# Hybrid decoder step on one core: the experts' loop on TensorE begins with its three counts and the former expert's turns

## The chip, the core and the metric

The kernel runs on one core of a Trainium2 chip. The metric is the device time of one execution in microseconds (us); the kernel before has a median of 1293.07 us over three runs (1290.18 to 1297.4).

## The reference

One layer of a hybrid decoder is computed for a prompt of 256 tokens and 8 samples of 8 tokens, 320 tokens in all, width 1024, in float32. The first part is adaLN, an input projection, retention and mLSTM heads and an output projection. The second part, which takes about three quarters of the time, is a mixture of experts:

```
logits = (x @ w_router + b_router)
top_vals, top_idx = lax.top_k(logits, 4)          # 4 of 32 experts for each token
gates = softmax(top_vals)
hu = xe @ w_up[e] + b_up[e]                       # 1024 -> 2048, for the tokens of expert e
gate = minimum(hu[:, :1024], 7.0)
lin = clip(hu[:, 1024:], -7.0, 7.0)
glu = gate * sigmoid(1.702 * gate)
y = ((lin + 1.0) * glu) @ w_down[e] + b_down[e]   # 1024 -> 1024
out = sum over the 4 experts of a token of gates * y
```

Every expert's weights are read: 8 MB of w_up and 4 MB of w_down for each of the 32 experts, about 403 MB.

## The kernel before

The code is written by hand, engine by engine, with semaphores; nothing is placed by a scheduler. Each engine has one program. SyncE (SP) issues the weights: w_up of an expert comes in four pieces of 2 MB, w_down in four of 1 MB, each piece with one fixed place in SBUF. `load_ups` (L435) waits until TensorE has done its last product from a piece before it loads the next expert's piece over it; `load_downs` (L440) does the same. So a late TensorE delays the transfers.

TensorE runs the experts in a loop of 32 turns, `expert(e)`. One turn has these steps: `down(e - 2)` (L1077 the bias, L1095 the products), from the third turn on; `up(e)` (L1049, L1053); `gather(e + 1)` (L1009), which picks the next expert's tokens by 72 small products with a one-hot matrix P and a three-part bfloat16 copy of the activations; `scatter(e, 0)` and `scatter(e, 1)` (L1105), which add a former expert's result to its tokens, from the third turn on; `turn_activations` (L1059), transposes of the activated hidden rows; `turn_weights` (L1113), transposes of the weighted one-hot matrix; and `scatter(e, 2)`. In the first two turns there is nothing to scatter, and `fill` (L518) multiplies a constant into a bank that nobody reads, 14 products in the first turn and 3 in the second.

The number of tokens of an expert is only known on the chip. `by_size` (L303 to L312) reads a count and branches to one of four copies of the code, for 32, 64, 96 or 128 slots. `count_at` and `count_two_back` (L1210, L1206) load a count from SBUF into a register (a TENSOR_LOAD with register operations around it); they run on TensorE's sequencer, the part of the engine that also takes the branches and hands products to the array. Rows of the profile call the sequencer PEldq. In order of the tokens the first experts have 96, 32, 32 and 96 slots; this is read from the forms of the products.

Ahead of the loop stands `gather_first` (L997): the same 72 products for the first expert, in nine groups of 8, each group behind the part of the activations that it reads. The last group, of the third part and third tile, waits for VectorE's last L2107. Behind it TensorE waits for `counts_ready` (L1212), which VectorE gave earlier. The results go through PSUM to `xg` by one copy on ScalarE (L1570) and one on VectorE (L2282), and `up(0)` waits for both (`xg_ready`).

CLEARED is the number by which VectorE raises the semaphore `added` before the loop; all waits on `added` count from it.

## Time and profile before

| what | value |
|---|---|
| median of three runs | 1293.07 us |
| the profiled execution | 1288.86 us, its span 1287.1 us |
[...]
| TensorE matmul busy | 1158.1 us, 90% |
| DMA over the span | 467.36 MB, mean 363 GB/s |
| DMA from 446 to 1255 us | 425 GB/s, share 1.01 |

### The profile page before, as it was taken

To read this page: it belongs to the slowest core of one execution; us is meant where nothing else is said; L and a number is where in the kernel's file an instruction comes from. 1 tells how busy PE (TensorE), PEld (TensorE's weight loads), DVE (VectorE), ACT (ScalarE), POOL (GpSimd) and SP (SyncE) were. 2 spreads that over 40 slices of the span, in tenths; PEclk is the share of its full clock that TensorE was granted. 3 is DMA by queue.
4 is the path that set the end of the run, shared out by engine and by line. 5 is a ranking of instruction groups with operands and counts; after the bars stand their busy time and mean duration, and the time that the engine had idled before them with its cause. 6 is when DMAs were issued, how large, how long until landed. Compare 5 with 4: busy or idle time off the path is not lost.

```text
span 1287.1 us, 23335 instructions
## 1 busy us (share of the span) xinstructions
PE 1158.1 (90%) x8688; PEld 567.6 (44%) x8691; DVE 376.0 (29%) x819; ACT 182.4 (14%) x357; POOL 71.1 (6%) x178
## 2 busy tenths in 40 slices
PE   5999999997889999998999998999777988888887
PEld 4655447544334445443455444444322334343332
DVE  0164214847211221331222122132211221221226
ACT  3112232213001100111101100010100000011001
POOL 1010000531000000000000000000000000000001
PEclk9999999998989999999999999999988999998999
DMA  9944635883689999999999999999999999999993
GB/s 367 362 157 170 243 132 197 254 319 139 257 339 407 397 427 424 428 425 427 427 425 427 424 425 426 425 410 427 426 427 427 426 426 427 424 425 426 427 425 150
DMA packets 62481, 467.36 MB, mean 363 GB/s; under 512 B 6538, under 2 KB 24910, under 8 KB 26730
## 3 DMA queue, kind: packets, MB, share of 16 engines
q1 hardware_dynamic: 59770, 461.86, 87.3%
q10 hardware_dynamic: 2288, 4.37, 1.1%
q0 software_dynamic: 384, 0.59, 0.2%
q8 instruction: 28, 0.46, 0.1%
q14 instruction: 11, 0.09, 0.0%
HBM read 459.78 MB, written 6.42 MB: 362 GB/s over the span
## 4 chain that ended last, share of the span: by engine, by line
PE 57%; DMA 36%; DVE 3%; issue 2%; ACT 1%; POOL 0%; SPq 0%; ACTq 0%; POOLq 0%; DVEq 0%
DMA mem<-in_w_up 34%; PE psum L1049 20%; PE psum L1095 9%; PE psum L681 6%; PE psum L1105 5%; PE psum L662 3%; PE psum L1009 3%; PE psum L868 2%; DMA mem<-in_mod_chunks 2%; PE psum L685 2%; PE psum L537 1%; PE psum L872 1%; PE psum L1113 1%; PE psum L1059 1%; PE psum L1053 1%
## 5 line engine op out<-in xcount | busy, mean ns | idle before, releaser
L1049 PE MATMUL psum<-mem 128*32 128x512 f32 (+2 forms) x2432 | 397.0, 622 | 77.7 <-DMA mem<-in_w_up 69.4
L1049 PEld LDWEIGHTS psum<-mem 128*32 128x32 f32 (+2 forms) x2432 | 136.0, 123 | 331.0 <-issue 192.9
L1095 PE MATMUL psum<-mem 128*32 128x512 f32 (+3 forms) x1024 | 208.6, 595 | 0.0
L2190 DVE TENSOR_SCALAR mem<-psum 128x256 f32<-128x256 f32 (+3 forms) x32 | 19.2, 602 | 545.0 <-PE psum L1053 545.0
L1105 PE MATMUL psum<-mem 128*128 128x512 f32 x360 | 143.1, 608 | 3.3 <-DVE mem L2191 2.2
L1095 PEld LDWEIGHTS psum<-mem 128*32 128x32 f32 (+3 forms) x1024 | 94.2, 128 | 87.8 <-issue 59.9
L2223 DVE TENSOR_TENSOR mem<-mem,psum 128x1024 f32<-128x1024 f32 (+1 forms) x90 | 94.1, 1045 | 94.4 <-PE psum L1105 94.4
L681 PE MATMUL psum<-mem 128*128 128x512 f32 x192 | 84.2, 595 | 0.0
L1498 ACT ACTIVATE mem<-mem 128x256 f32<-128x256 f32 (+3 forms) x32 | 17.9, 561 | 451.5 <-DVE mem L2190 451.5
L1009 PEld LDWEIGHTS psum<-mem 128*128 128x128 bf16 x2232 | 73.3, 98 | 18.1 <-issue 17.9
L1009 PE MATMUL psum<-mem 128*128 128x64 bf16 (+1 forms) x2232 | 77.0, 195 | 0.0
L1105 PEld LDWEIGHTS psum<-mem 128*128 128x128 f32 x360 | 49.0, 171 | 52.0 <-issue 47.5
L1718 POOL CAST mem<-mem 128x128 bf16 (+1 forms) x33 | 10.9, 330 | 937.7 <-PE psum L1095 894.1
L681 PEld LDWEIGHTS psum<-mem 128*128 128x128 f32 x192 | 36.0, 190 | 43.7 <-issue 43.6
L2161 DVE TENSOR_SCALAR mem<-mem 128x128 bf16<-128x128 f32 (+1 forms) x99 | 22.2, 281 | 69.3 <-issue 69.2
L1514 ACT COPY mem<-psum 128x256 f32<-128x256 f32 (+2 forms) x29 | 14.1, 485 | 183.9 <-PE psum L1095 183.9
L662 PE MATMUL psum<-mem 128*128 128x320 f32 x128 | 36.7, 448 | 2.0 <-DVE mem L1778 2.0
L1248 ACT COPY mem<-psum 128x320 f32<-128x320 f32 (+9 forms) x65 | 25.0, 395 | 95.1 <-PE psum L681 68.1
L1520 ACT COPY mem<-psum 128x320 f32<-128x320 f32 x32 | 13.7, 428 | 155.0 <-PE psum L1105 148.2
L537 PE MATMUL psum<-mem 128*32 128x128 f32 x768 | 25.1, 286 | 7.4 <-DMA mem<-in_mod_chunks 6.5
L662 PEld LDWEIGHTS psum<-mem 128*128 128x128 f32 x128 | 25.0, 196 | 13.1 <-DMA mem<-in_in_chunks 2.1
L1531 ACT COPY mem<-psum 128x1024 f32<-128x1024 f32 x30 | 30.5, 1018 | 0.0
(276 smaller groups left out, 799.6 us busy)
## 6 DMA issues: line engine op xcount, KB each, us to landing
mem<-in_w_up SPq DMA_DIRECT2D x128, 2048.0 KB, 22.0
mem<-in_w_down SPq DMA_DIRECT2D x128, 1024.0 KB, 16.0
mem<-in_mod_chunks SPq DMA_DIRECT2D x12, 2048.0 KB, 12.5
mem<-in_in_chunks SPq DMA_DIRECT2D x8, 2048.0 KB, 10.1
mem<-in_out_chunks SPq DMA_DIRECT2D x2, 2048.0 KB, 9.9
mem<-in_x_prompt ACTq DMA_DIRECT2D x2, 1024.0 KB, 7.1
mem<-in_state_ret SPq DMA_DIRECT2D x4, 512.0 KB, 8.7
mem<-in_state_mlstm_c SPq DMA_DIRECT2D x4, 512.0 KB, 7.8
```

The lines of the kernel that those rows point to most:

```text
L537: last = pe.matmul(psum[32 * t:32 * t + 32, bank, 0:128], cT[:, k, :], w[:, k, 128 * t:128 * t + 128], start=(k == 0), stop=False)
L662: last = pe.matmul(psum[:, q % BANKS, 0:NTOK], w[:, k, 128 * m:128 * m + 128], hT[:, k, :], start=(k == 0), stop=(k == KD - 1))
L681: last = pe.matmul(psum[:, q % BANKS, :], hT[:, k, tok(t)], w[:, k, :], start=(k == 0), stop=(k == KD - 1))
L685: last = pe.matmul(psum[64 * u:64 * u + 64, q % BANKS, 0:256], hT[:, k, tok(t)], w[:, k, 256 * u:256 * u + 256], start=(k == 0), stop=(k = ...
L868: last = pe.matmul(psum[:, 6 + u, :], hT[:, k, tok(t)], w[:, k, :], start=(k == 0), stop=(k == KD - 1))
L1009: last = pe.matmul(psum[:, 4 + k // 4, 128 * (k % 4):128 * (k % 4) + slots], h2p[:, part, t, dealt(k)], P[:, t, 0:slots], start=(part == 0 ...
L1049: last = pe.matmul(out, xg[:, 2 * c + h, cols], moving, start=(c + h == 0), stop=False)
L1095: last[c] = pe.matmul(psum[slots * q:slots * q + slots, first + u, :], turned, place(c, 2, D)[:, piece % 2, 512 * u:512 * u + 512], start= ...
L1105: last = pe.matmul(out, G[:, tok(t)], yd[:, u, :], start=True, stop=True)
L1248: act.copy(*pairs[-1]).then_inc(S("evacuated"), 1)
L1531: act.copy(yd.rearrange("p u n -> p (u n)"), flat(6, D)).then_inc(S("y_copied"), 1)
L2223: TT(v, v, src, ALU.add).then_inc(S("added"), 1)
```

## The change

Three things move in TensorE's program, and no other engine's work changes, apart from the number CLEARED by which VectorE raises `added` (1 before, 3 now, in the waits too).

The turn is cut at another place. Its last steps, `turn_activations`, `turn_weights` and `scatter(e, 2)`, stand now at the head of the next turn as `turn_end(e - 1)`, and behind the loop for the last expert. A turn begins by loading three counts (of the former expert, of its own and of the next one) where it began with `down` and loaded one count ahead of it and two behind it; the one of `down` is still loaded. The last group of 8 products of the first gather moves into the first turn, where `turn_end` would stand. In the first turn the unread products are 26 where they were 14, and in the first two turns they stand ahead of the waits for the gate and linear halves.

```diff
-        CLEARED = 1
+        CLEARED = 3
@@ gather_first
                     for t in range(NT):
-                        pe.wait_ge(S(f"part{part}"), t + 1)
-                        for k in range(KD):
-                            last = pe.matmul(...)
-                last.then_inc(S("gathered"), 1)
+                        if part < 2 or t < NT - 1:
+                            gather_part(part, t)
+            def turn_end(e, count):
+                pe.wait_ge(S("xg_ready"), e + 3)
+                by_size(pe, count, lambda slots: turn_activations(e, slots))
+                pe.wait_ge(S("added"), 3 * e + 1 + CLEARED)
+                turn_weights(e, 2)
             def expert(e):
+                count_before, count, count_next = count_at(e), count_at(e + 1), count_at(e + 2)
+                with pe.If(e >= 1):
+                    turn_end(e - 1, count_before)
+                    with pe.If(e >= 1 + BEHIND):
+                        scatter(e - 1, 2)
+                    with pe.Else():
+                        pe.nop().then_inc(S("scattered"), 1)
+                    pe.nop()
+                with pe.Else():
+                    gather_part(2, NT - 1).then_inc(S("gathered"), 1)
                 with pe.If(e >= BEHIND):
                     by_size(pe, count_two_back(e), lambda slots: down(e - 2, slots))
...
-                count, count_next = count_at(e + 1), count_at(e + 2)
                 by_size(pe, count, lambda slots: up(e, e, slots))
                 gather(e + 1, count_next, e + 1, e)
-                pe.wait_ge(S("gate_ready"), e + 1)
-                pe.wait_ge(S("lin_clipped"), e + 1)
                 with pe.If(e >= BEHIND):
                     pe.wait_ge(S("y_copied"), e + 1)
+                    pe.wait_ge(S("gate_ready"), e + 1)
+                    pe.wait_ge(S("lin_clipped"), e + 1)
                     scatter(e, 0)
                     scatter(e, 1)
                 with pe.Else():
-                    pe.nop().then_inc(S("scattered"), 1)
-                    pe.nop().then_inc(S("scattered"), 1)
                     with pe.If(e < 1):
-                        fill(14, 6)
+                        fill(26, 6)
                     with pe.Else():
                         fill(3, 6)
-                pe.wait_ge(S("xg_ready"), e + 3)
-                by_size(pe, count, lambda slots: turn_activations(e, slots))
-                pe.wait_ge(S("added"), 3 * e + 1 + CLEARED)
-                turn_weights(e, 2)
...
+                    pe.wait_ge(S("gate_ready"), e + 1)
+                    pe.wait_ge(S("lin_clipped"), e + 1)
+                    pe.nop().then_inc(S("scattered"), 1)
                     pe.nop().then_inc(S("scattered"), 1)
@@ behind the loop
+            turn_end(NE - 1, count_at(NE))
+            scatter(NE - 1, 2)
```

The first place is TensorE's program from the last group of the first gather to the first turn. Before:

```order
L997 MATMUL psum<-mem 128x128 [waits part2]
L997 MATMUL psum<-mem 128x128 x7
L1212 UNCONDITIONAL_BRANCH [waits counts_ready]
L1118 COMPARE_AND_BRANCH
L1206 ISA
L1206 TENSOR_LOAD mem
L1206 ISA x2
L303 COMPARE_AND_BRANCH
```

Here L997 is the last group, L1212 the loop's start, L1118 the branch that the first two turns take over `down` with its count (L1206). Now:

```order
L1226 UNCONDITIONAL_BRANCH [waits counts_ready]
L1226 ISA
L1224 TENSOR_LOAD mem
L1224 ISA x3
L1224 TENSOR_LOAD mem
L1224 ISA x3
L1224 TENSOR_LOAD mem
L1224 ISA x2
L1131 COMPARE_AND_BRANCH
```

```order
L1131 UNCONDITIONAL_BRANCH
L1002 MATMUL psum<-mem 128x128 [waits part2]
L1002 MATMUL psum<-mem 128x128 x7
L1138 UNCONDITIONAL_BRANCH
L1140 COMPARE_AND_BRANCH
```

The last group, now L1002, stands behind the wait for the counts and behind three loads (L1224), and the branch over `down` (L1140) behind the group.

The second place is TensorE's program at the end of a turn, from the unread products (L518) on. Before, with the transposes (L1059, L1113) still ahead of the loop's branch (L1212):

```order
L518 MATMUL psum<-mem 128x256 x14
L1135 UNCONDITIONAL_BRANCH
L518 MATMUL psum<-mem 128x256 x3
L1137 UNCONDITIONAL_BRANCH
L1139 REGISTER_ALU
L303 COMPARE_AND_BRANCH [waits xg_ready]
```

Now the loop's branch (L1226) follows at once, and what stands behind it is the head of the turn shown above:

```order
L518 MATMUL psum<-mem 128x256 x26
L1153 UNCONDITIONAL_BRANCH
L518 MATMUL psum<-mem 128x256 x3
L1155 UNCONDITIONAL_BRANCH
L1152 UNCONDITIONAL_BRANCH [waits gate_ready,lin_clipped]
L1226 REGISTER_ALU
L1226 COMPARE_AND_BRANCH
```

So three loads of counts now stand between a turn's unread products or scatter and its transposes.

## Rows read from the trace of the kernel before

**Rows 1.** The page: TensorE's w_up products; busy us, mean ns, idle before, its releaser.
```profile
L1049 PE MATMUL psum<-mem 128*32 128x512 f32 (+2 forms) x2432 | 397.0, 622 | 77.7 <-DMA mem<-in_w_up 69.4
```

**Rows 2.** Busy time by stretch: engines, granted clock (PEclk), DMA share, GB/s.
```profile
320.00:331.00 11.00, 8.56 (x57) 2.09 (x61) 4.70 (x10) 0.11 (x1) 0.00 (x0) 0.70 0.02 4
354.00:360.00 6.00, 4.07 (x25) 1.13 (x29) 0.85 (x3) 1.20 (x3) 0.00 (x0) 0.77 0.22 57
438.00:442.00 4.00, 3.91 (x35) 1.14 (x29) 1.67 (x7) 0.23 (x2) 0.28 (x1) 1.00 0.72 307
446.00:1255.00 809.00, 731.63 (x5399) 336.00 (x5399) 191.73 (x358) 83.43 (x139) 15.57 (x54) 0.98 1.01 425
```

**Rows 3.** Waits of SyncE's DMA queue, 320 to 446: us, times, longest.
```profile
SPq L435 <- PE psum L1049: 85.5, 17, 31.4
```

**Rows 4.** The chain of waits around the loop's start: start us, us, what.
```profile
314.26 2.27 DVE mem L2107 x2
...
316.57 0.64 PE psum L997 x8
...
317.94 2.83 issue
320.77 1.06 PE psum L1049
321.82 1.68 issue
323.50 21.88 PE psum L1049 x188
```

**Rows 5.** Sequencer's operations by line, 316 to 321: durations ns, first and last start.
```profile
L1118 PEldq COMPARE_BRANCH  x1: 369/369/369, 316.8 to 316.8; - x1
...
L1210 PEldq FUSED_REGOPS  x4: 51/103/160, 317.2 to 318.7; - x4
...
L303 PEldq COMPARE_BRANCH  x1: 1142/1142/1142, 319.0 to 319.0; - x1
```

**Rows 6.** DMA traffic, 316 to 326, in 40 slices of 0.25 us; instruction packets.
```profile
GB/s 0 0 0 0 0 0 0 66 0 0 0 0 0 0 0 0 0 0 0 66 0 0 0 0 0 0 0 0 0 0 0 0 0 0 66 0 0 0 0 0
...
q8 instruction: 3, 0.05, 2.2%
```

**Rows 7.** The chain of waits in the first three turns.
```profile
348.67 2.65 issue
351.32 1.70 PE psum L518 x14
...
354.62 1.46 issue
356.08 8.77 PE psum L1049 x64
...
367.28 0.76 issue
...
369.71 1.72 issue
...
387.22 7.00 PE psum L1049 x64
```

**Rows 8.** Sequencer's operations by line in the first and second turn.
```profile
L1019 PEldq COMPARE_BRANCH  x1: 2187/2187/2187, 348.0 to 348.0; - x1
...
L1210 PEldq SEQ_ASSERT  x2: 18/18/18, 354.6 to 355.4; - x2
...
L1018 PEldq COMPARE_BRANCH  x1: 169/169/169, 366.8 to 366.8; - x1
```

**Rows 9.** The chain in the turn of expert 2.
```profile
398.71 3.49 PE psum L1105 x8
...
403.86 0.07 issue
```

**Rows 10.** DMA queues that fetch instructions, 356 to 1250: packets, MB, share.
```profile
q14 instruction: 2, 0.02, 0.0%
```

More of the change, by code:

```diff
@@ L994, in gather_first, with gather_part @@
                     for t in range(NT):
-                        pe.wait_ge(S(f"part{part}"), t + 1)
-                        for k in range(KD):
-                            last = pe.matmul(psum[:, 4 + k // 4, 128 * (k % 4):128 * (k % 4) + 128],
-                                             h2p[:, part, t, dealt(k)], P[:, t, :],
-                                             start=False, stop=(part == 2 and t == NT - 1 and k % 4 == 3))
-                last.then_inc(S("gathered"), 1)
+                        if part < 2 or t < NT - 1:
+                            gather_part(part, t)
+            def gather_part(part, t):
+                pe.wait_ge(S(f"part{part}"), t + 1)
+                for k in range(KD):
+                    last = pe.matmul(psum[:, 4 + k // 4, 128 * (k % 4):128 * (k % 4) + 128],
+                                     h2p[:, part, t, dealt(k)], P[:, t, :],
+                                     start=False, stop=(part == 2 and t == NT - 1 and k % 4 == 3))
+                return last
             def gather(i, count, turned, e=None):
@@ L1132, in expert @@
                 with pe.Else():
-                    pe.nop().then_inc(S("scattered"), 1)
-                    pe.nop().then_inc(S("scattered"), 1)
                     with pe.If(e < 1):
-                        fill(14, 6)
+                        fill(26, 6)
                     with pe.Else():
                         fill(3, 6)
-                pe.wait_ge(S("xg_ready"), e + 3)
-                by_size(pe, count, lambda slots: turn_activations(e, slots))
-                pe.wait_ge(S("added"), 3 * e + 1 + CLEARED)
-                turn_weights(e, 2)
-                with pe.If(e >= BEHIND):
-                    scatter(e, 2)
-                with pe.Else():
+                    pe.wait_ge(S("gate_ready"), e + 1)
+                    pe.wait_ge(S("lin_clipped"), e + 1)
+                    pe.nop().then_inc(S("scattered"), 1)
                     pe.nop().then_inc(S("scattered"), 1)
```

## The prediction, made before the changed kernel was run

> **What bounds the kernel now.** I read the page first, then the busy time by stretch, then SyncE's waits, and last the chain of waits with the sequencer's own operations at the places that change. From 446 to 1255 us the DMA engines are full (share 1.01, 425 GB/s), and there they set the pace [rows 2]. TensorE idles 69.4 us for w_up over the whole run [rows 1], so work that is taken from or given to TensorE in those 800 us is mostly a matter of its own slack. Before 446 it is the other way round: the DMA share is 0.02 from 320 to 331, 0.22 from 354 to 360 and 0.72 from 438 to 442 [rows 2]. SyncE waits there for TensorE's last product from a w_up piece, 85.5 us in 17 waits, the longest 31.4 [rows 3]. Since all later transfers follow without a gap, what TensorE does later or earlier up to its `down` of about 438, moves the end by the same amount. So the change is worth what it does to TensorE's path from the first gather to the turn of expert 3.
>
> That path is held by "issue" at six places: 2.83 us behind the first gather and 1.68 behind the first product of `up(0)` [rows 4], 2.65 between the second gather and the unread products, 1.46 ahead of `up(1)`, and 0.76 and 1.72 around the second turn's end [rows 7]. They are the sequencer's. Two kinds of work are in them. A load of a count takes 0.8 us: the two at L1210 end 0.8 apart, at 354.6 and 355.4 [rows 8]; the first two, between 317.2 and 319.0, take 0.9 each [rows 5]. And a branch can be held: L303 for 1.14 us at 319.0 [rows 5], L1019 for 2.19 us at 348.0 [rows 8], where such a branch else takes 0.17 (L1018, [rows 8]). In 316 to 326 nothing moves on the DMA engines but three instruction packets of queue q8, at 317.8, 320.9 and 324.6 [rows 6]. The first comes 1 us behind the branch L1118 (316.8), and L303's branch is over at 320.2 (319.0 + 1.14), 2.4 behind the packet; the second comes 0.7 behind that, and the stalled products go on at 323.50, 2.6 behind it [rows 4, 5, 6]. I read these packets as the program's next piece, sent for when the sequencer enters a piece: from entering one piece to running in the next 3.05 us once (317.15 to 320.2) and 3.3 us once (320.2 to 323.5).
>
> [...]
>
> **The first gather to `up(0)`: +2.2 us.** Before: the last group's data are there at 316.53 (314.26 + 2.27), the group starts at 316.57, both copies are done at 317.94, and `up(0)` runs from 323.50 on, after one product [rows 4]. Now the three loads stand ahead of the last group. The group before it needs only the first of the two L2107, which by half of 2.27 ends at 315.4, and issues at about 315.7. From there: three loads at 0.9, 0.9 and 0.8 give 318.4, the branch over `turn_end` 0.3, so the last group starts at 318.7, 2.1 later than before. Its copies took 1.37 from the group's start (316.57 to 317.94), so `xg_ready` is at 320.1. That isn't last. Behind the group the branch over `down` enters the next piece of the program at 318.8 and lands one further, at 321.9 (+3.05); the branch to the copy for 96 slots lands one further again, at 325.2 (+3.3); the register operations ahead of the first product took 0.55 (320.2 to 320.77), and `up(0)` runs from 325.7, against 323.50. I counted the program's pieces in the compiled programs, taking the boundary at the stall behind the first product: before there are a jump, a jump and a sequential entry ahead of `up(0)`'s second product; now the boundary lies right behind the last group, and the copy for 96 slots lies whole in its piece. So two held entries are left of two, and the loads ahead of them are pure delay. Bounds: if the later start fetches the copy's code in time, the stall of 1.68 goes, and the term is -1.7; if a third entry is held it is 2.2 + 3.3 = +5.5. I take +2.2, since two entries are what both orders need by the count.
>
> **The first turn's end to `up(1)`: +2.5 us.** Before, from the end of the held branch (350.2) to `up(1)` at 356.08 are 5.9 us, in which the two loads stand behind the transposes and beside ScalarE's copy of G [rows 7, 8]. Now: 0.6 from the held branch to the first unread product; the sequencer runs some 16 products ahead, so of 26 about 10 must have started before it goes on, 10 x 0.12 (1.70 / 14, [rows 7]) = 1.1; the two waits and two signals and the loop's branch 0.9; three loads 2.4; branches and register operations to the first transpose 0.7; together 5.7. From the unread products' end to `up(1)` before were 3.1 us (351.32 + 1.70 = 353.02, to 356.08); the second load's 0.8, which ended behind G's copy (355.4), is no more in them, and the branches past `down` bring 0.3: 2.6. So 5.7 + 2.6 = 8.3 against 5.9, +2.4; the held branch's end is known to 0.1, and I write +2.5. The waits for the gate and linear halves, behind the unread products now, were long over. Bounds: if the sequencer isn't held by the queue and one more load is hidden, 2.5 - 1.1 - 0.8 = +0.6; if nothing of the loop's own operations overlaps, +3.3. I take +2.5.
>
> **The second turn's end to `down(0)`: +2.7 us.** Before, from L1018's branch at 366.8 to `down(0)` at 371.43 are 4.6 us, all of it the sequencer's pace: 0.76 and 1.72 of issue and short products between them, with the one load of `down`'s count [rows 7, 8]. The two loads for `up(2)` came behind `down(0)`'s products, whose many microseconds hid them. Now the same stretch holds the three loads of the turn's head and the one for `down`, four for one. One after the other: 0.8 to the unread products, 0.9 of waits, signals and loop branch, 2.4 of loads, 0.4, the transposes with their branches 1.2, signals and branches 0.4, the load 0.8, 0.4: 7.3, which is 2.7 more. Bounds: +1.6 (one of three loads beside the transposes) and +3.2 (every branch at 0.2 instead of 0.1). DMA can't hide it: SyncE waits for `down(0)`'s products to load w_down, and up to 442 the engines run short between its transfers [rows 2, 3].
>
> **Later turns: +0.2 us.** The three loads come beside `scatter(e, 0)` and `scatter(e, 1)`, which take 3.49 us [rows 9]; 3 x 0.8 and the branch 0.4 fit under them. The load for `down` stays beside `scatter(e, 2)`, where issue is 0.07 [rows 9]. Two such turns lie on the path; without that cover each would cost up to 0.8. From 446 on, both are in TensorE's slack. Behind the loop one load more stands under the last scatter.
>
> **The clock: 0.** [...] The 26 unread products add 1.4 us of work, but the loads behind them add 2 us of idle between them and `up(1)`. [...]
>
> **The sum.** 2.2 + 2.5 + 2.7 + 0.2 + 0 = +7.6 us. The profiled execution took 1288.86 us, so it would take 1296.5. It lies 4.2 below the median of the runs; against 1293.07 the forecast is 1300.7, and I say 1300.5. All low bounds together give -1.7 + 0.6 + 1.6 + 0 - 1.8 = -1.3, all high ones 5.5 + 3.3 + 3.2 + 1.6 + 1.5 = +15.1. They won't all fall on one side, so the forecast's own range is 1294 to 1307.
>
> **Rivals.** *The two stalls go (faster).* The place is the start of `up(0)`. If the code is fetched ahead of need because the sequencer enters the loop while the part's data still come, the 1.68 goes and of the 2.83 some 2 go; if at 348.0 the branch isn't held either, 2.19 more; and the kept clock gives 1.77. That is -7.6 with nothing for the loads: 1285.5. It decides from the point where the last group issues before 317 us. Against it: the three loads alone take until 318.4, and each packet follows an entry, none leads it [rows 5, 6]. Chance 0.12.
>
> *The transfers hide it (no change).* If w_up(1)'s and w_down(1)'s transfers, not TensorE, set 354 to 390, the delays of the two turn ends vanish and only +2.2 and half of the rest stay: about +3.5, 1296.5. For it: TensorE is never seen to be waited for where the share is full. Against: the share is 0.22 ahead of `up(1)`'s release and still 0.72 at 438, behind both steps [rows 2]. With the forecast's lower half, which also ends within 0.5%, this gives 0.38 for no change; the rival alone has 0.15.
>
> *The loop no longer stays in the engine (much slower).* From 356 to 1250 no packet fetches TensorE's code: the only two there are of queue q14 [rows 10], those that came with the held branches of queue q8 [rows 6], so today the loop is held whole. The new turn is some 45 instructions longer by my count. If that is too many, one held branch of 2.2 to 3.3 us comes in each of 30 turns, 66 to 99 us, less the 69.4 of TensorE's slack, which isn't where it is needed: about +25, 1318. [...] Chance 0.05.
>
> **How the numbers follow.** Forecast 0.68, the three rivals 0.12, 0.15 and 0.05. Less than 0.5% of this kernel's time, 6.5 us, can't be told from no change. The forecast lies at +7.6 and so just beyond; of its 0.68 I give 0.44 to slower and 0.24 to within. So slower 0.44 + 0.05 = 0.49, same 0.24 + 0.14 = 0.38, faster 0.12 + 0.01 = 0.13. The range takes the no-change rival and the spread of the three runs and reaches from 1287 to 1309.
>
> **What would show it.** In the profile of the changed kernel: the last group of the first gather at 318.7 (2 us later than 316.57); `up(0)`'s second product near 325.7; two held entries ahead of it; the branch behind the second gather held again for 2 us or so; three loads 0.8 apart between the unread products and the transposes, and an idle of some 2 us there; `up(1)` at about 360.8 and `down(0)` at 378.8; issue below 0.3 ahead of `down` in the turns of experts 2 and 3; DMA share below 0.1 until about 333; no instruction packet of TensorE's queue between 370 and 1250. A last group before 317.5, or `up(0)` running before 323.5, would make the first term wrong; `down(0)` less than 1 us later than `up(1)` is later would make the third wrong; packets in the later turns would mean the third rival.

## The result: 0.69% slower, and the profile after

The changed kernel took 1301.64 us (median of 7 runs, 1296.33 to 1302.82) against 1291.31 (7 runs) for the kernel before. The ratio is 1.0069, with a 95% interval of 1.0051 to 1.0088: between 6.6 and 11.4 us slower, at the middle 8.9. The forecast was 1300.5, +7.6 us, in a range of 1287 to 1309, and "slower" had 0.49. The profiled execution of the changed kernel took 1302.5 us (span 1300.7), 13.6 more than that of before; most of the 4.7 us between the pair of profiles and the ratio is accounted for at the end of this section.

The page's row for the `w_up` products, to set beside [rows 1] (busy us, mean ns, idle ahead and its releaser):

```profile
L1054 PE MATMUL psum<-mem 128*32 128x512 f32 (+2 forms) x2432 | 394.4, 618 | 73.5 <-DMA mem<-in_w_up 65.4
```

TensorE does the same products in the same time and waits for w_up 4 us less. The loss isn't in the long stretch. The stretches of the changed kernel's trace (busy time of PE, PEld, DVE, ACT and POOL with counts, granted clock, DMA share, GB/s) say so too:

```profile
321.00:333.00 12.00, 2.90 (x23) 1.06 (x24) 7.16 (x20) 1.87 (x2) 0.00 (x0) 0.71 0.02 5
330.90:334.90 4.00, 4.00 (x20) 0.99 (x24) 0.97 (x4) 0.00 (x0) 0.00 (x0) 0.50 0.03 6
359.90:364.50 4.60, 4.60 (x26) 3.20 (x26) 0.67 (x3) 0.00 (x0) 0.00 (x0) 0.63 0.53 221
367.30:371.30 4.00, 3.96 (x40) 1.32 (x44) 0.30 (x2) 0.48 (x2) 0.00 (x0) 1.00 0.31 57
450.00:454.00 4.00, 4.00 (x37) 1.84 (x35) 1.56 (x5) 0.43 (x1) 0.00 (x0) 1.00 0.88 373
458.50:1267.50 809.00, 730.41 (x5392) 335.66 (x5389) 190.99 (x357) 82.68 (x137) 14.70 (x54) 0.98 1.01 425
```

The 809 us behind the loop's first turns have the share of 1.01 and the 425 GB/s that [rows 2] have; they are only later. Before them the DMA engines have nothing to do again (0.02), and SyncE's queue waits for TensorE, 91.3 us in 17 waits where [rows 3] have 85.5:

```profile
SPq L435 <- PE psum L1054: 91.3, 17, 36.6
```

Where the time came in, the chain of waits shows (start us, us, what), to be read against [rows 4, 7, 9]:

```profile
315.80 5.35 PE psum L1002 x64
321.16 1.77 issue
322.93 0.64 PE psum L1002 x8
...
324.29 6.59 issue
330.88 23.50 PE psum L1054 x192
354.37 0.65 PE psum L1058 x12
355.02 2.21 PE psum L1014 x72
357.23 2.63 issue
359.86 4.67 PE psum L518 x26
364.53 0.61 issue
...
367.34 7.08 PE psum L1054 x64
...
376.84 0.35 issue
377.19 0.50 PE psum L518 x3
377.69 2.98 issue
...
383.46 1.06 PE psum L1082 x2
384.52 15.30 PE psum L1100 x32
399.82 7.00 PE psum L1054 x64
...
416.45 0.11 issue
```

And the sequencer's own operations (durations ns min/median/max, first and last start), against [rows 5, 8]:

```profile
L1224 PEldq TENSOR_LOAD <-mem x3: 313/314/490, 320.2 to 322.0; - x3
L1140 PEldq COMPARE_BRANCH  x1: 3835/3835/3835, 323.1 to 323.1; - x1
L303 PEldq COMPARE_BRANCH  x1: 3261/3261/3261, 327.0 to 327.0; - x1
L1024 PEldq COMPARE_BRANCH  x1: 2569/2569/2569, 356.6 to 356.6; - x1
L1224 PEldq TENSOR_LOAD <-mem x3: 300/308/311, 362.3 to 363.8; - x3
L1224 PEldq TENSOR_LOAD <-mem x3: 297/300/313, 378.0 to 379.6; - x3
```

The reader is to see four things. The three loads now begin at 320.2, and the gather's last group waits for them: 1.77 us of issue ahead of it. Behind the group two branches are held, 3.84 and 3.26 us, and `up(0)` begins behind them. The second turn begins with three loads whose cost is the 2.98 of issue. And issue ahead of expert 2's `down` is 0.11.

I cut the path of both profiles at five points that every kernel of this study has: the first gather's first product, the first uninterrupted product of `up(0)` (330.88 above), the ends of the second and third gathers (357.23 and 376.84), and the start of `up(2)` (399.82). The lengths between them are A, B, C and D.

| us | A: gather to `up(0)` | B: to end of 2nd gather | C: to end of 3rd | D: to `up(2)` | sum |
|---|---|---|---|---|---|
| before | 11.2 | 25.2 | 18.6 | 19.9 | 74.9 |
| after | 15.1 | 26.4 | 19.6 | 23.0 | 84.1 |
| difference | +4.0 | +1.2 | +1.0 | +3.0 | +9.2 |

The sum of +9.2 is what the ratio of the runs gives (+8.9). Another 3.4 us of the pair of profiles lie ahead of the gather, in code that both kernels share: its first product stands at 312.3 in the one profile and at 315.7 in the other. They arise between 255 and 271 us, where the products of L868 ran longer in the profile of after (15.70 us for 32 of them, 14.00 in that of before): from 250 to 271.5 the granted clock was 0.84 there (0.51 from 268 on) and 1.00 in that of before. The kernel with the group ahead of the loop has the same code there, had 1.00 too, and its gather begins at 312.2. So this is a difference of single executions, and it is left out of every comparison below. The last 1 us of the 13.6 lies behind `up(4)` and isn't accounted for.

A to D are of single executions too, and the clock comes into A as well. The 64 products of the first gather that stand ahead of its last group took 5.42 us in the profile of after and 4.05 in that of before. In the changed kernel with 14 unread products, whose code is the changed kernel's up to `up(0)`, they took 4.43. Their stretches in these three profiles, after, before and 14 unread:

```profile
315.70:321.20 5.50, 5.46 (x65) 5.25 (x64) 3.96 (x8) 4.21 (x7) 0.00 (x0) 0.67 0.01 3
312.30:316.40 4.10, 4.06 (x65) 3.87 (x64) 3.84 (x8) 3.73 (x6) 0.00 (x0) 0.92 0.00 0
312.70:317.20 4.50, 3.96 (x65) 3.60 (x64) 4.35 (x9) 4.21 (x6) 0.00 (x0) 1.00 0.00 0
```

With the same code ahead of `up(0)`, A is 15.1 in the one profile and 13.7 in the other, and for the kernel before it is 11.2 and, with 26 unread products, 11.8. A difference of A below 1.5 us between two profiles is therefore not shown to be the kernel's.

### The profile page after: what moved, and what is told of

Its sections match the earlier page's. It is cut to its first block, busy times and chain, and to the rows that moved or that the text cites. A ratio compares the mean times of both kernels' runs of the same rounds, so it can differ in the third digit from the quotient of the medians.

```text
span 1300.7 us, 23515 instructions
## 1 busy us (share of the span) xinstructions
PE 1165.5 (90%) x8700; PEld 575.1 (44%) x8703; DVE 376.4 (29%) x819; ACT 182.3 (14%) x357; POOL 70.6 (5%) x178
## 4 chain that ended last, share of the span: by engine, by line
PE 59%; DMA 34%; issue 2%; DVE 2%; ACT 1%; POOL 0%; SPq 0%; POOLq 0%; ACTq 0%; DVEq 0%
DMA mem<-in_w_up 32%; PE psum L1054 20%; PE psum L1100 9%; PE psum L681 6%; PE psum L1110 5%; PE psum L1014 3%; PE psum L662 3%; PE psum L868 2%; DMA mem<-in_mod_chunks 2%; PE psum L685 2%; PE psum L537 1%; PE psum L1064 1%; PE psum L1118 1%; PE psum L872 1%; PE psum L1058 1%
## 5 line engine op out<-in xcount | busy, mean ns | idle before, releaser
L1110 PE MATMUL psum<-mem 128*128 128x512 f32 x360 | 142.6, 606 | 2.9 <-DVE mem L2207 1.9
L681 PE MATMUL psum<-mem 128*128 128x512 f32 x192 | 84.2, 595 | 0.0
L1110 PEld LDWEIGHTS psum<-mem 128*128 128x128 f32 x360 | 49.0, 171 | 51.0 <-issue 46.2
L1734 POOL CAST mem<-mem 128x128 bf16 (+1 forms) x33 | 10.1, 305 | 948.8 <-PE psum L1100 900.1
L681 PEld LDWEIGHTS psum<-mem 128*128 128x128 f32 x192 | 36.0, 190 | 43.7 <-issue 43.6
L1536 ACT COPY mem<-psum 128x320 f32<-128x320 f32 x32 | 13.7, 427 | 168.6 <-PE psum L1110 154.9
L868 PE MATMUL psum<-mem 128*128 128x512 f32 x64 | 31.5, 649 | 1.2 <-ACT mem L1434 1.2
L537 PE MATMUL psum<-mem 128*32 128x128 f32 x768 | 25.1, 286 | 7.8 <-DMA mem<-in_mod_chunks 6.9
L2188 DVE TENSOR_SCALAR mem<-mem 128x128 f32<-128x128 f32 (+1 forms) x99 | 28.3, 343 | 12.2 <-PE psum L1118 8.3
## 6 DMA issues: line engine op xcount, KB each, us to landing
mem<-in_in_chunks SPq DMA_DIRECT2D x8, 2048.0 KB, 10.1
```

Source lines behind the costliest of these rows:

```text
L537: last = pe.matmul(psum[32 * t:32 * t + 32, bank, 0:128], cT[:, k, :], w[:, k, 128 * t:128 * t + 128], start=(k == 0), stop=False)
L681: last = pe.matmul(psum[:, q % BANKS, :], hT[:, k, tok(t)], w[:, k, :], start=(k == 0), stop=(k == KD - 1))
L868: last = pe.matmul(psum[:, 6 + u, :], hT[:, k, tok(t)], w[:, k, :], start=(k == 0), stop=(k == KD - 1))
L1110: last = pe.matmul(out, G[:, tok(t)], yd[:, u, :], start=True, stop=True)
L2188: last = TSC(Pg[0:n, t, :].rearrange("p (q s) -> p q s", s=slots), sl[0:n, :].unsqueeze(1).to_broadcast([n, 128 // slots, slots]), pos[0:n ...
```

## The experiments

The theory: four things make A to D longer, (1) the loads of counts ahead of products, 0.8 each, (2) the branches held while a piece of the program is fetched, whose number and length depend on where code lies, (3) the clock, up or down, (4) the place of the gather's last group. The rivals give all of A to the group's place, or to the loads alone.

That a long branch of TensorE waits for its code is read from the fourteen profiles together. Its conditional branches (652 to 713 in each) took 0.16 to 0.17 us in the median; 68 took over 1 us (1.14 to 7.61), none of the others over 0.47. Each of the 68 ended 1.2 to 1.5 us after the end of a packet of queue q8, and after each of the 19 on the way to `up(0)` the next packet began 0.66 to 0.76 us later. A packet of q8 has 16384 bytes. The kernel with one entry more, which adds code to TensorE's program alone, has 29 of them where before has 28, with the other queues' packets the same. A piece of the program means in this document what one such packet brings.

In the table, "runs" is the ratio of the timed runs to those of before on the same chip, turned into us; "sum" is A + B + C + D less the 74.9 of before, from the one profile.

| kernel | A | B | C | D | sum | runs | ratio [95%] |
|---|---|---|---|---|---|---|---|
| after, group ahead of the loop | 14.2 | 25.4 | 19.8 | 22.3 | +6.8 | +12.3 | 1.0095 [1.0072, 1.0118] |
| after, 14 unread products | 13.7 | 26.4 | 21.0 | 22.3 | +8.5 | +9.2 | 1.0071 [1.0043, 1.0098] |
| after, two counts late | 12.8 | 25.6 | 33.2 | 23.0 | +19.7 | +18.9 | 1.0146 [1.0118, 1.0173] |
| the same, 14 unread | 12.7 | 25.6 | 26.6 | 24.6 | +14.6 | +25.2 | 1.0195 [1.0161, 1.0229] |
| before, three groups behind a branch | 10.5 | 25.1 | 18.9 | 21.4 | +1.0 | +0.5 | 1.0004 [0.9981, 1.0026] |
| before, one entry more | 15.9 | 25.3 | 20.0 | 18.5 | +4.8 | +4.3 | 1.0033 [1.0020, 1.0046] |
| before, three groups, shifted | 7.8 | 25.4 | 17.4 | 21.2 | -3.1 | -4.4 | 0.9966 [0.9952, 0.9979] |
| before, loop too long | 15.0 | 25.7 | 27.4 | 18.4 | +11.7 | +58.7 | 1.0455 [1.0432, 1.0478] |
| after, shifted | 12.5 | 25.4 | 19.7 | 22.3 | +5.0 | +5.6 | 1.0043 [1.0026, 1.0060] |
| after, two counts late, shifted | 11.8 | 26.3 | 18.6 | 21.0 | +2.8 | +3.0 | 1.0023 [1.0007, 1.0039] |
| before, shifted | 9.1 | 25.4 | 21.2 | 18.5 | -0.7 | -2.1 | 0.9984 [0.9966, 1.0003] |
| before, 26 unread products | 11.8 | 25.9 | 19.1 | 20.1 | +2.0 | +1.0 | 1.0008 [0.9993, 1.0023] |

Where no code is fetched again, the two columns agree within 1.4 us in all but the first row, so the four lengths hold what each edit does; in the first row the profiled execution was the fastest of its four (1297.97 against a median of 1303.8), and what the others lost isn't in the profile.

**The group's place.** The changed kernel with the last group ahead of the loop as before:

```diff
-                        if part < 2 or t < NT - 1:
-                            gather_part(part, t)
+                        last = gather_part(part, t)
+                last.then_inc(S("gathered"), 1)
...
-                    gather_part(2, NT - 1).then_inc(S("gathered"), 1)
+                    pe.nop()
```

> The changed kernel with the last group of the first gather back ahead of the loop; its three loads stay at the head of the turn. My theory (the start of up(0) is set by two held entries into pieces of the program, one behind the other, which begin only when the sequencer has done the three loads): up(0) starts as late as in the changed kernel, within 0.5 us, and the time is the changed one's, +0.6 to +0.9% over the kernel before, although the group itself runs 2 to 3 us earlier. Rival (the moved group delays xg and xg sets the start): up(0) starts 2 to 3 us earlier than in the changed kernel and the time is about +0.45%.

The chain of this kernel:

```profile
316.45 0.64 PE psum L1002 x8
...
317.81 8.53 issue
326.34 22.57 PE psum L1054 x192
```

The group starts at 316.45, where it was before, and `up(0)` nevertheless starts 14.2 us behind the gather's first product, not 11.2: the sequencer reaches the two held branches (3212 and 2982 ns here) only behind the loads. So the group's place isn't what costs the time in A; it is dead time that the group fills. (A is 0.9 below the changed kernel's 15.1, where 0.5 at most was expected, and 0.5 above the 13.7 of the same code with 14 unread products.) As a kernel it is no better than the change (1.0095 against 1.0069, the intervals overlap).

**The unread products.** Fourteen for 26 in the changed kernel (`fill(26, 6)` to `fill(14, 6)`), and later the reverse in the kernel before (`fill(14, 6)` to `fill(26, 6)`).

> The changed kernel with 14 unread products in the first turn instead of 26. Theory: 26 took 4.67 us at half clock and kept the clock for up(1) (7.08 us instead of 8.77); with 14 the stretch from the second gather to up(1) shrinks by 0.5 to 1.5 us, since the three loads then set it, and up(1) takes 8.8 us again: the sum is the changed kernel's within 1 us. Rival (the longer filling is what costs): 2 us or more faster than the changed kernel. Rival (the clock is not due to them): up(1) stays at 7.1 us.

> The kernel before with 26 unread products in its first turn for 14: that part of the change alone. Theory: the 12 further products cost 1.2 us (0.10 each at full clock) to 2.1 us (0.18 each at half clock) less what was idle ahead of the activations' turns, and keep the clock up over up(1), which then takes 7.1 us for 8.8: net -1.0 to +0.5 us, ratio 0.999 to 1.001. Rival: the products hold up the turns and the clock isn't gained, as up(1)'s weights or the held branch decide: +1.5 to +2 us, ratio 1.001 to 1.0015, up(1) still at 8.8 us.

Either way nothing that the runs can tell. The trade is seen in C. In the changed kernel 14 products took 2.74 us for 4.67, but `up(1)` 8.84 for 7.08, and C is 21.0 for 19.6, so 26 are worth 1.4 there; in the kernel before 26 gave `up(1)` 7.1 for 8.77, and C is 19.1 for 18.6, so they cost 0.5. The 12 further products eat most of what the clock gives back, since the granted clock was only 0.50 over 16 of them (360.4 to 363.5): 4.67 / 26 = 0.18 each, where the 14 of [rows 7] took 0.12.

**The counts.** The changed kernel with only the former expert's count at the head:

```diff
-                count_before, count, count_next = count_at(e), count_at(e + 1), count_at(e + 2)
+                count_before = count_at(e)
...
                     pe.nop()
+                count, count_next = count_at(e + 1), count_at(e + 2)
                 by_size(pe, count, lambda slots: up(e, e, slots))
```

> The changed kernel with only the former expert's count loaded at the head of the turn, the two others behind down as before. Theory (loads of counts where nothing covers them cost 0.8 us each): the last group starts 1.5 us earlier, up(0) some 1.6 us earlier than in the changed kernel, down(0) another 1.5 us earlier; in all 3 to 5 us faster than the changed kernel, +0.2 to +0.4% over the kernel before. Rival (the cut of the turn itself, not the loads, costs): within 1 us of the changed kernel, +0.6 to +0.75%.

> The changed kernel with the counts of its own and the next expert loaded behind down again (one load at the head) and with 14 unread products, so that the loop is 24 instructions shorter than in x3_counts_late. x3 was 1.5% slower than before, since its profile shows TensorE's code fetched a second time in the second turn. Theory: where that doesn't happen, two loads less at the head save 2.5 to 4 us against x2_fill_14 (which loads all three and was +0.7%): +0.3 to +0.5% over the kernel before. Rival (loads don't matter): as x2, +0.7%. If the code is fetched again here too, +1.4% and seven or so more packets after 350 us.

A fell by 2.3, with the gather's first half at a granted clock of 0.50 in both profiles (315.4 to 318.0 here, where its 64 products took 5.23 us, and 315.8 to 318.5 in the changed kernel's). The two loads still stand ahead of `up(0)`, but between the two held branches, and there they cost little: the second branch was held 1.48 us for 3.26. But the kernel lost 10 us more than the change did, and the chain and the DMA queues say how:

```profile
362.20 5.23 issue
367.43 9.87 PE psum L1054 x64
377.29 0.22 PE psum L1058 x4
377.51 5.55 issue
383.06 3.93 PE psum L1014 x72
386.99 2.41 issue
```

Between 358 and 420 queue q8 brings eight packets, where the changed kernel has one, at 362.4, and none from 370 to 1250 (below): the loop's code was fetched a second time, in its second turn. With 14 unread products ten packets came between 358 and 430, and a branch was held for 7.6 us even in the third turn.

```profile
q8 instruction: 8, 0.13, 1.0%
```

So these two runs say nothing of the counts. I had expected neither, and shifted the loop to see whether it goes with its place. The shift, here and in three other kernels, is 48 tiny products at the start of the program, where TensorE waits for its first loads; they are 192 instructions (96 matmuls and 96 weight loads more on the page).

```diff
+            for _ in range(48):
+                pe.matmul(psum[0:32, 7, 0:8], ident[:, 0:32], ident[:, 0:8], start=True, stop=True)
```

> The changed kernel with only the former expert's count at the loop's head and the two others behind down, as in x3_counts_late, and with the same 48 tiny products ahead. If x3's loss (+10 us against the changed kernel) is only that the code of the loop was fetched a second time in the second turn, an accident of where the loop lies, it goes here: no q8 packets behind the first pass, and a time within 3 us of z1_after_shifted, at or below it by 1 to 1.5 us since the loads behind down(0) are taken while TensorE still works. If taking the counts late itself sends the loop's code out again (rival), the packets between 370 and 440 us are there again and the ratio is 1.013 or more.

> The changed kernel with 48 tiny unread products (192 instructions of TensorE) at the start of the program, so that the experts' loop lies 192 instructions further on against the 16 KB pieces of code. If the first gather's end to up(0) is late because the sequencer is held at its entries into further pieces (theory), the length from the gather's first product to up(0) changes with this shift alone: from 15.2 us to 11 to 13 us, and the ratio to the kernel before falls from 1.007 to 1.002 to 1.005. If it is the code that the change added ahead of up(0) that is late (three loads and their branches, rival), the shift does nothing: 14 to 15 us and 1.006 to 1.009. The three loads in the second turn stay, so down(0) still begins about 2.5 us later than before counted from the second turn's gather, under both.

In the shifted kernel with late counts no packet of q8 comes between 359 and 1260; what is left of the instruction queues is

```profile
q14 instruction: 2, 0.02, 0.0%
```

The runs gained 16 us against the same code unshifted. Its chain behind `up(1)`, to be compared with the changed kernel's 377.69 2.98 and 383.46:

```profile
372.41 0.34 issue
372.75 0.50 PE psum L518 x3
373.26 1.49 issue
...
376.05 1.49 issue
377.54 1.06 PE psum L1084 x2
```

From the third gather's end to `down(0)` are 5.1 us; in the shifted changed kernel 6.6; before 4.15 (367.28 to 371.43). Two loads taken from the head give 1.5 us there, and 1.2 ahead of `up(1)` (9.0 for 10.2). Between the shifted pair the sum differs by 2.2 us and the runs by 2.6. The two intervals against before overlap (1.0007 to 1.0039 and 1.0026 to 1.0060), but the twelve runs of each on one chip differ by 3.0 us in their means, 1.3 to 4.7 with 95%. That is the price of the two loads' place at the same length and the same shift; 3 to 5 us had been expected. The kernel that is left, with one load at the head, still stands 5.0 us above the shifted kernel before (1.0023 against 0.9984), and no run takes these 5 us apart.

**Held entries into pieces of the program.** Four kernels. The first adds one entry that isn't needed, ahead of the loop of the kernel before; the branch is always taken, over 248 instructions that never run:

```diff
+            with pe.If(count_at(1) > 300):
+                fill(124, 6)
+            with pe.Else():
+                pe.nop()
             with pe.Fori(0, NE) as e:
```

> The kernel before with a block of 248 instructions that never runs between the first gather and the loop, jumped over behind a load of one count. Theory of held entries: the way to up(0) now enters one more piece of the program that isn't there yet; up(0) starts 0.9 us (the load) plus 3.0 to 3.8 us (the entry) later, 3.9 to 4.7 us in all, and the whole run is as much longer, +0.3 to +0.4%. Rival (the holds of before have nothing to do with the length of the code): 0.9 to 1.2 us later.

```profile
L1118 PEldq COMPARE_BRANCH  x1: 3098/3098/3098, 317.1 to 317.1; - x1
```

The branch L1118, 369 ns in [rows 5], is held 3098 ns, A is 4.7 longer and the runs 4.3. The hold is 2.7 of it. The load of a count that the added condition needs and its branch are 1.6 (L1118 starts 6.08 us behind the gather's first product, before 4.48), and L303 is held 0.6 longer. So an entry costs more than the work that was added, though none of its 248 instructions runs. From 316 to 329 us queue q8 brings four packets here and three in the kernel before.

The second puts three groups of the first gather behind a taken branch in the loop, so that the sequencer is in the loop's later code while their data come (and waits for the counts there, no longer ahead of the loop):

```diff
-                for part in range(3):
+                for part in range(2):
...
+                    with pe.If(e < 1):
+                        gather_part(2, 0)
+                        gather_part(2, 1)
+                        gather_part(2, 2).then_inc(S("gathered"), 1)
+                    with pe.Else():
+                        pe.nop()
+                pe.wait_ge(S("counts_ready"), 1)
                 count, count_next = count_at(e + 1), count_at(e + 2)
```

> The kernel before, with the last three groups of the first gather moved behind the branch over down in the first turn (nothing else moved, 14 unread products, the two loads behind the groups). Theory of held entries: the first of the two entries is now waited out beside the first six groups, at about 314 to 317 us, the second begins at the branch to the copy for 96 slots; up(0) runs from about 322 us on instead of 323.5: 1 to 2 us faster than before, -0.1%. Rival (the holds come from something else than code): the groups run at 317 and up(0) starts no earlier than before, time the same or up to 2 us longer.

> x4_jump_ahead (last three groups of the first gather behind the branch over down) with 192 instructions of tiny unread products at the very start, where TensorE waits for its first weights, so that the boundaries of the pieces lie 192 instructions elsewhere in the loop. Theory: after the groups only one entry is left ahead of up(0), and it has been sent for when the groups' own piece was entered; up(0) runs 9.5 us or less behind the first product of the first gather, where the kernel before takes 11.2 and x4 took 10.5. 2 to 3 us faster than before, -0.15 to -0.25%. Rival: the same as x4, no gain, if it isn't the boundaries that hold the branches.

> The kernel before with the same 48 tiny products ahead and nothing else. y3_ahead_aligned was 0.34% faster than the kernel before, with both this shift and the three last groups of the first gather put behind a taken branch. If the shift alone does it (theory), the gather's first product to up(0) is 8 to 9 us and the ratio is 0.996 to 0.998. If it needs both (rival), it stays at 10 to 11.5 us and 0.999 to 1.001. The tiny products themselves lie in the wait at the start for the loads and cost nothing in either.

Alone it gives 0.7 of A, less than two profiles of one code differ by, and nothing in the runs. Alone the shift gives 2.1 of A and loses 2.6 in C, where 4.10 us of issue stand behind the second gather for 2.65 and the 14 unread products took 3.16 for 1.70; D is 1.4 shorter, since `down(0)` took 13.73 for 14.73, with a granted clock of 1.00 in its first 4 us where before had 0.77; the interval ends just beyond 1. Together they give 3.4 of A and 0.34% in the runs, the only kernel of the study that is faster than the one before, and clearly faster than the same groups unshifted (1.0004 [0.9981, 1.0026]). Against the shift alone the intervals overlap. In it L303 is held 467 ns, where [rows 5] have 1142 and the changed kernel 3261:

```profile
318.88 1.77 issue
320.64 22.50 PE psum L1055 x192
```

In the changed kernel A fell by 2.6 with the same shift, or by 1.2 against the 13.7 of the other profile of the same code: its first branch is no longer held, and the second for longer.

```profile
L303 PEldq COMPARE_BRANCH  x1: 4976/4976/4976, 322.5 to 322.5; - x1
```

The sum of both holds fell from 7.10 to 5.31 us (336 and 4976 ns). But shifted, the change still stands 7.6 us above the shifted kernel before (1.0043 against 0.9984). The shift's own gain, 3.3 us of the changed kernel and 2.1 of the kernel before, isn't clear of the noise: the intervals of the changed kernel overlap (1.0026 to 1.0060 and 1.0051 to 1.0088), and that of the shifted kernel before takes in 1. But the change's cost isn't a matter of one unlucky place.

**A loop that is too long.** In the kernel before, a block of 252 instructions that never runs, inside the turn: the loop goes from 1560 instructions to some 1820.

```diff
+                with pe.If(count > 300):
+                    fill(126, 6)
+                with pe.Else():
+                    pe.nop()
```

> The kernel before with a block of 252 instructions that never runs inside the turn, jumped over by one branch: a turn is then some 1820 instructions long instead of 1560. [...]

Queue q8 from 425 to 730 us, where before has none:

```profile
q8 instruction: 18, 0.29, 0.4%
```

The kernel is 4.6% slower, 59 us. I set the starts of all `w_up` products of its profile against those of before. It is 14.5 us late at `up(2)`, 2.8 of it ahead of the gather and 8.8 in C, where six packets come from 361 to 376: there too the code was fetched again. It then loses 16 us at one place, 20 at a second and 8 at a third, where q8 brings nine packets (from 427 to 474), nine (675 to 729) and two (867 and 916); in between and from there on the lag is constant to some 3 us. So such a loop isn't fetched in every turn, which the third rival had assumed, and a turn in which it is costs some 8 to 20 us. This is what the third rival was about; it priced the case at +25. The changed kernel's loop of 1605 instructions was not fetched again: from 370 to 1250 us no packet of q8 came. Where a limit of the length would lie, and why only some turns are hit, no run shows.

## Why the prediction was right, and which step of it was not

The direction, the place and most of the mechanism were right. That 1300.5 lay 1.1 us from the median of 1301.64 is in part luck: the forecast stood on a median before of 1293.07, which seven runs put at 1291.31, and of the change itself it had 7.6 where the runs gave 8.9 (6.6 to 11.4). "Slower" had 0.49, "no change" 0.38. Step by step:

- **What bounds the kernel.** Right. Share and rate of the 809 us are the same, and what A to D lost is what the runs lost: `up(2)` starts 12.6 us later in the profile of after, `up(4)` 12.4 (3.4 of each lies ahead of the gather), and the last piece of w_up lands 13.8 later.
- **The first gather to `up(0)`: predicted +2.2, measured +4.0 in this profile. This is the term furthest off,** with its mechanism right. The three loads took their 2.5 us (320.2 to 322.7) and two held entries stood ahead of `up(0)`, as the count of pieces said. Two parts were too small. The last group came 7.2 us behind the gather's first product, not 6.4 (318.7 less 312.31), since the gather's first half ran at a granted clock of 0.50 (315.8 to 318.5) and so the loads began later; at a granted clock of 1.00, with 14 unread products, it came at 6.45. And from the group to `up(0)` were 7.95 us, not 7.0: the holds were 3.84 and 3.26 where before's traces of an entry gave 3.05 and 3.3, and the operations around them took 0.85 more; with 14 unread products the holds were 3.33 and 2.98. So in that profile of the same code the term is 13.7 less 11.2, +2.5, 0.3 from the forecast, and how much of the miss is the kernel's and how much one execution's stays open. "Pure delay" was right for the loads, and the kernel with the group ahead of the loop shows it (14.2). The promised `up(0)` at 325.7 was 330.88, of which 3.4 is the later start that both kernels can have. Shifted, the same term is 12.5 less 9.1, +3.4, so +2.2 was rather too low.
- **The first turn's end: predicted +2.5, measured +2.7** (357.23 to 367.34 is 10.1; before 348.67 to 356.08 is 7.4). The number is right and its inside isn't. I had the loads behind some 10 unread products and about 2 us idle behind them. That the sequencer runs some 16 products ahead holds: its branch behind the 26 starts at 361.23, when 9 of them have started, and L1019 of [rows 8] with 17 of the gather's products still to start. But the products took 4.67 us for 26, 16 of them at a granted clock of 0.50, the loads (362.3 to 364.4) ran beside them, and only 0.61 of issue was left. So the promised idle of 2 us isn't there. The forecast added the products' time to that of the loads, and they run side by side: in single profiles the same length is +2.3 with the loads and 14 products (352.85 to 362.54), +2.2 with 26 products in the kernel before (351.30 to 360.95), and +2.7 with both.
- **The second turn's end: predicted +2.7, measured +2.5** (6.6 for 4.15, from the third gather's end to `down(0)`). The three loads stand at 378.0 to 380.1 in 2.98 us of issue. The shifted pair agrees with the price: two loads away give 1.5 back.
- **Later turns: predicted +0.2, measured -0.2** from `up(2)` to `up(4)`, nothing. Issue ahead of `down` was 0.11 in the one and none in the other, below the promised 0.3.
- **The clock: predicted 0, measured about 0, as a sum of three.** The low bound of -1.8 is the 1.77 us by which `up(1)` outlasted `up(2)` in [rows 7], 8.77 for 7.00; the high one of +1.5, a like loss ahead of `down(0)`, was an estimate that no run shows. `up(0)` and its gather +1.2, `up(1)` -1.7 (7.08 for 8.77, close to the low bound), `down(0)` +0.6 (15.30 for 14.73). The granted clock in the first 4 us of each shows it: 0.50 in `up(0)` and 1.00 in `up(1)` (rows above), against 0.62 and 0.66 in the kernel before:

```profile
323.50:327.50 4.00, 4.00 (x24) 1.01 (x28) 1.98 (x7) 0.00 (x0) 0.00 (x0) 0.62 0.03 6
356.00:360.00 4.00, 3.92 (x24) 1.12 (x28) 0.00 (x0) 0.00 (x0) 0.00 (x0) 0.66 0.21 41
```

  I hadn't counted on a change in `up(0)`; the bounds named only `up(1)` and `down(0)`. Its +1.2 isn't due to the longer idle ahead of it: with the group ahead of the loop the idle is longer still (8.53 us of issue for 6.59), and B is 25.4. What decides it isn't shown.

The terms add up to 2.2 + 2.5 + 2.7 + 0.2 + 0 = 7.6 against 4.0 + 2.7 + 2.5 - 0.2 + 0.1 = 9.1.

Of the rivals, the stalls that go (faster) needed the last group ahead of 317 us; it came at 322.9, and the packets of q8 at 324.6 and 327.7 followed the entries at 323.1 and 327.0. The transfers hid nothing: the share was 0.02 from 321 to 333. And the loop stayed in the engine: the instruction queues from 370 to 1250 have only

```profile
q14 instruction: 2, 0.02, 0.0%
```

The 0.05 of the last rival was my estimate; that this loop of 1605 instructions stays whole, only the run shows. The rival was nearer than its 0.05 looked: moving two loads within the turn, at the same length, was enough to fetch the loop a second time.

**What stays open.** Why the loop was fetched again in the two kernels with late counts. It isn't the length (1605 and 1581 instructions, as many as the change's 1605 or fewer), and it went when the loop lay 192 instructions further on. In both, two packets came within 0.7 us of each other at the loop's first branch back (358.6 and 359.3 in the one), and in the loop that was too long within 0.4, where the kernels that stayed whole have one there; that a branch back meets a fetch that is under way is argued, not shown. Nor is it shown why the three timed runs beside the profiled one of the kernel with the group ahead of the loop were 6 us slower than it. And of the 7.6 us between the shifted pair of before and after, only the 2.6 of two loads' place are shown by an edit; the rest is read from the chains.

## What to carry to other kernels

Ahead of a stretch where transfers fill the time (here 809 us at a share of 1.01), a microsecond of one engine's control code cost about a microsecond of the kernel: with one entry more A was 4.7 us longer and the runs 4.3. Find which loads of counts and which branches stand between the last product and the next, and take each behind products that are long enough: here that was worth 2.6 us for two loads. The loop's first pass had costs of its own here, held entries of 1.1 to 5.0 us each, that depended on where the code lay: the two ahead of `up(0)` were 7.10 us in the changed kernel and 5.31 with 192 instructions more at the program's start. When an edit is compared, compare it at two placements before the difference is put down to what it does, and look at the granted clock of a stretch before two profiles of it are compared.

## What the runs showed of the hardware

- A never-run block of 248 instructions ahead of the loop cost 4.3 us with its load and branch, and one of 252 in the loop 59 us; 48 tiny products in a wait, moving the code by 192 instructions, took 16 us off the kernel with late counts, whose loop was fetched a second time without them (1.0146 to 1.0023).
- TensorE's sequencer took 0.8 us for each load of a count (three starts between 378.0 and 379.6, the last range check at 380.1), beside products if these were already queued (362.3 to 364.4, while the 26 ran until 364.5).
- 26 products of no use took 4.67 us, at a granted clock of 0.63 on the mean, and behind them `up(1)` took 1.7 us less. As work to keep the clock up they brought between 1.4 us and a loss of 0.5, in profiles alone.
- A turn in which the loop's code was fetched again took 8 to 20 us longer: 8.8, 16, 20 and 8 in the loop that was too long, and 13.6 in C with late counts (33.2 for the changed kernel's 19.6).
- The same code ahead of the gather put its first product anywhere from 311.1 to 315.7 us in the ten profiles without the shift, so a pair of single profiles can be 5 us off where the medians aren't. Between before and after, 3.3 us of it came while the granted clock was 1.00 in the one and 0.84 in the other (250 to 271.5 us).
